# Three rounded weight blocks instead of four, a sixteenth weight slot, and quarters for the last block alone

**Profile.** The page is one execution under the profiler, slowest core; times in us unless marked ns, Lnnn a source line. Parts: engine busy times, 40 slices in busy tenths (PEclk is TensorE's granted clock), DMA queues, the critical chain, the costliest instruction groups (busy, mean ns, idle before and its releaser), DMA issues. The chain is left out here.

```text
span 913.6 us, 11499 instructions; the slowest of 8 cores (907.1 to 913.6 us)
## 1 busy us (share of the span) xinstructions
PE 874.0 (96%) x4665; PEld 727.3 (80%) x4665; DVE 678.3 (74%) x502; ACT 584.5 (64%) x515; POOL 27.5 (3%) x45
## 2 busy tenths in 40 slices
PE   8999999999999999999999999999999898899777
PEld 7999999999998777788888788888877776677555
DVE  5654554554556568798888798888789998999786
ACT  4644343443445676777777677777587786988674
POOL 1000000000000004000000000000000000000000
PEclk9999999999999999999999999999999999999999
DMA  8999975554553996999999999999999999999991
GB/s 255 334 330 337 298 245 190 191 190 146 189 185 139 257 311 218 303 330 339 333 334 333 337 334 335 338 335 335 336 336 334 334 339 320 337 339 338 328 314 59
DMA packets 39667, 262.99 MB, mean 288 GB/s; under 512 B 4688, under 2 KB 4960, under 8 KB 8992
## 3 DMA queue, kind: packets, MB, share of 16 engines
q1 hardware_dynamic: 38176, 257.40, 84.2%
q0 software_dynamic: 1440, 4.87, 2.0%
HBM read 260.55 MB, written 1.70 MB: 287 GB/s over the span
## 5 line engine op out<-in xcount | busy, mean ns | idle before, releaser
L726 DVE TENSOR_TENSOR wlo_sb<-raw_sb,whi_sb 128x2048 fp32r<-128x2048 f32 x239 | 544.2, 2294 | 176.4 <-ACT whi_sb L422 175.4
L422 ACT ACTIVATE whi_sb<-raw_sb 128x2048 fp32r<-128x2048 f32 x240 | 454.4, 1907 | 183.5 <-PE bank L1154 90.8
L1152 PE MATMUL bank<-whi_sb,xhi_sb 128*128 128x512 f32 x360 | 145.0, 403 | 2.0 <-DVE wlo_sb L726 1.0
L1153 PE MATMUL bank<-wlo_sb,xhi_sb 128*128 128x512 f32 x360 | 142.4, 395 | 0.0
L1154 PE MATMUL bank<-whi_sb,xlo_sb 128*128 128x512 f32 x360 | 142.1, 395 | 0.0
L1258 PE MATMUL bank<-xhi_sb,whi_sb 128*128 128x256 f32 x480 | 134.4, 280 | 1.7 <-DVE wlo_sb L726 1.7
L1259 PE MATMUL bank<-xlo_sb,whi_sb 128*128 128x256 f32 x480 | 134.0, 279 | 0.0
L1260 PE MATMUL bank<-xhi_sb,wlo_sb 128*128 128x256 f32 x480 | 134.0, 279 | 0.0
L1258 PEld LDWEIGHTS bank<-xhi_sb,whi_sb 128*128 128x128 f32 x480 | 90.1, 188 | 2.2 <-DVE wlo_sb L726 1.9
L1260 PEld LDWEIGHTS bank<-xhi_sb,wlo_sb 128*128 128x128 f32 x480 | 90.2, 188 | 0.0
L1259 PEld LDWEIGHTS bank<-xlo_sb,whi_sb 128*128 128x128 f32 x480 | 89.8, 187 | 0.3
(11 more groups left out here) (227 smaller groups left out, 954.8 us busy)
## 6 DMA issues: line engine op xcount, KB each, us to landing
raw_sb<-weights SPq DMA_DIRECT2D x239, 1024.0 KB, 22.0
raw_sb<-weights SPq DMA_DIRECT2D x20, 256.0 KB, 10.7
x_sb<-x SPq DMA_DIRECT2D x2, 512.0 KB, 5.7
z_sb<-norm_post POOLq DMA_DIRECT2D x2, 512.0 KB, 14.2
first_states_sb<-state POOLq DMA_DIRECT2D x1, 512.0 KB, 8.5
last_states_sb<-state POOLq DMA_DIRECT2D x1, 512.0 KB, 9.4
state_out<-first_states_sb POOLq DMA_DIRECT2D x1, 512.0 KB, 7.6
state_out<-last_states_sb POOLq DMA_DIRECT2D x1, 512.0 KB, 12.6
```

The lines of the kernel that those rows point to most:

```text
L422: act.activation(whi[:, n % NHI, 0:width(n)], raw[slot_of[n]][:, 0:width(n)], ACT.Copy).then_inc(w_hi, 1)
L726: dve.tensor_tensor(wlo[slot_of[n]][:, 0:width(n)], raw[slot_of[n]][:, 0:width(n)], whi[:, n % NHI, 0:width(n)].bitcast(F32), ALU.subtract ...
L1152: pe.matmul(out, hi, w[0], start=start, stop=False)
L1153: pe.matmul(out, hi, w[1], start=False, stop=False)
```

**Starting point.**

| what | value |
|---|---|
| time, median of 3 runs | 914.03 us (913.81 to 914.96) |
| profiled execution: its time, span of its slowest core | 915.66 us, 913.6 us |
| spans of the eight cores | 907.1 to 913.6 us |
| TensorE matmul busy | 874.0 us (96%) |
| VectorE busy | 678.3 us (74%) |
| ScalarE busy | 584.5 us (64%) |
| low split `wlo_sb`, VectorE L726 | 239 of 2294 ns |
| high split `whi_sb`, ScalarE L422 | 240 of 1907 ns |
| HBM read | 260.55 MB |

**Reference program.**

```python
def swiglu_ffn(x, w_gate, w_up, w_down):
    return (jax.nn.silu(x @ w_gate) * (x @ w_up)) @ w_down
...
        h = swiglu_ffn(rms_norm(x, norm_pre[i, 0]), ffn_w_gate[i, 0], ffn_w_up[i, 0], ffn_w_down[i, 0])
        x = x + 0.5 * rms_norm(h, norm_post[i, 0])
        hn = rms_norm(x, norm_pre[i, 1])
        if i % N_MIXERS == 0:
            h, st = gla_mixer(hn, s0, gla_w_in[j], gla_w_gate2[j], gla_b_gate[j], gla_norm[j], gla_w_out[j])
        else:
            h, st = sgu_mixer(hn, sgu_w_in[j], sgu_b_in[j], sgu_ln_g[j], sgu_ln_b[j],
                              sgu_w_s[j], sgu_b_s[j], sgu_w_out[j])
        x = x + rms_norm(h, norm_post[i, 1])
        h = swiglu_ffn(rms_norm(x, norm_pre[i, 2]), ffn_w_gate[i, 1], ffn_w_up[i, 1], ffn_w_down[i, 1])
        x = x + 0.5 * rms_norm(h, norm_post[i, 2])
```

**Change tried.** The number of slots in the ring goes from 15 to 16 and the number of `whi` buffers from 4 to 3; with them AHEAD goes from 3 to 2, so the splits that stood one block further ahead at the boundaries between stages are left out there and follow inside the stage. Of the four last blocks only the last comes in quarters; the other three are loaded and split whole.

```diff
@@ -30,8 +30,8 @@
 OWN = 64
 BANK = 512
 CHUNK = 2048
-RING = 15
-NHI = 4
+RING = 16
+NHI = 3
 AHEAD = NHI - 1
 RMS_EPS = 1e-6
 LN_EPS = 1e-5
@@ -125,7 +125,7 @@
     def width(n):
         return DK * RANK_ROWS if n == Z_CHUNK else CHUNK
 
-    PIECED = (0,) + tuple(range(COUNT - 4, COUNT))
+    PIECED = (0, COUNT - 1)
     PIECES = 4
     PIECE = CHUNK // PIECES
 
@@ -469,7 +469,6 @@
                         split_piece(0, q)
                     first_x_columns(1)
                     split(1)
-                    split(2)
                     return
                 if folded(b) and b < LAST:
                     act.wait_ge(*y_done(b, 1, 0))
@@ -481,7 +480,6 @@
                     x_columns(1, 0)
                     square_y(1, 1)
                     square_x(1, 0)
-                    split(chunk0[1] + 3)
                     x_columns(1, 1)
                     square_x(1, 1)
                     return
@@ -501,7 +499,6 @@
                     for h in range(2):
                         act.wait_ge(g_row_mm, 2 * (b + 1 - FIRST_SPREAD) + h + 1)
                         act.activation(z[:, 1, half(h)], GAIN_BANKS[h][:, :], ACT.Copy).then_inc(g_spread, 1)
-                split(chunk0[b] + 2)
 
             def ffn(b):
                 rows = PLAN[b][3]
@@ -658,7 +655,7 @@
                         act.activation(o_hi_buf[:, 4 * i + part:4 * i + 4:VT, :], turned_heads(i, part), ACT.Copy,
                                        scale=g_head[:, part:part + 1]).then_inc(o_hi, 1)
                 act.wait_ge(o_sq, HEADS)
-                ahead(14, 14)
+                ahead(14, 15)
 
             def sgu(b):
                 for m, (what, c, i) in enumerate(order_of["sgu"]):
@@ -1004,7 +999,7 @@
                                                  o_hi_buf[:, tiles, :].bitcast(F32), ALU.mult, ALU.subtract).then_inc(o_lo, 1)
                     update_states(2 * i)
                     update_states(2 * i + 1)
-                ahead(13, 14)
+                ahead(13, 15)
 
             def sgu(b):
                 dve.wait_ge(small_in, 16 * SMALL)
```

**Predicted.** The prediction took the load stream to set the end from about 365 us, with compute as the very end: 914.0 - 3.1 (sixteenth slot) + 1.7 (later last blocks) = 912.6 us, range 910.5 to 917.5 us.

**After the run.** Slower: a run takes 2.8% more time than it did.

The kernel with the change took 940.62 us, the kernel before beside it 914.50 us: 1.0278 of it, 95% interval 1.0255 to 1.0301, so 26 us slower. The profiled execution took 940.58 us, with spans of 935.3 to 938.5 us on the eight cores.

A forecast was written before the change was run, and what follows sets the result against it.

The forecast's parts named there:

- The attention and the boundaries keep their order closely enough that I count nothing there.: Attention stage and stage boundaries: operation order stays close enough to before, so no time was added to the sum.
- From about 365 us on the load stream sets the end: From about 365 us: loads set the end, DMA share 1.00 from 400 us; compute waits 14.5 us for landings.
- A slot is worth 3.1 us: Load stream: a sixteenth slot takes one more 1.05 MB block in idle DMA time; later blocks land 3.1 us earlier.
- The end is 1.7 us longer: Kernel end: TensorE reaches its last 7.7 us some 7.2 us after its restart instead of 5.5 us, 1.7 us later.
- its four terms: Kernel end: last activation 0.6 us after TensorE's restart, third-last block 1.9 us ScalarE, 2.3 us VectorE, second-last block 2.2 us.
- The rival: Last two stages: rounding waits for TensorE one block longer, 17 us, end about 918 us; slower by over 0.2%: chance 0.24.

**Why the prediction was wrong.**

The forecast was 912.6 us, 0.2% faster, with 917.5 us as the upper end; the kernel took 940.62 us against 914.50 us.

**The main cause.** It is the lost rounded buffer together with the shorter lookahead that it brings: these alone, with 15 slots and four blocks in quarters as before, made the kernel 1.0362 times as long (1.0329 to 1.0395) on a chip where the kernel before took 906.2 us, and the full change made it 1.0359 times as long (1.0344 to 1.0374) on one where it took 906.18 us. They act in two ways. First, the splits of the weight blocks are issued two blocks ahead instead of three, and ScalarE and VectorE work strictly in their program order. An operation that waits for TensorE is therefore reached with one block less in hand, and the next split stands behind it although its weights have landed. That place in the order alone, with four buffers and 15 slots kept, made the kernel 1.0250 times as long as before (1.0233 to 1.0268): 928.20 against 906.2 us. Second, a split waits longer for its buffer; that is the rest, about a third of the loss on that chip. The largest piece of it is the first boundary between stages, where a split that waits 6.49 us for its buffer stands ahead of the square of row tile 0; moved behind it, the full change took 933.18 instead of 939.58 us. The Trainium skill, in PSUM — Partial Sum Buffer, section Engine vs sequencer instructions, calls the queues of ScalarE, VectorE and GpSimd strictly first in, first out. The traces agree: with two ahead, ScalarE's split started at 817.15 us, right behind an activation that had waited 2.56 us.

On the chip of the result, with its slower loads, the two ways share the loss more evenly, since waiting for landings hid most of what the last stage lost. Of 24.0 us on one core 10.95 us had come by the end of the attention. On the faster chip the same mark came at 370.21 us with four buffers and three ahead, at 371.27 us with the order alone changed, and at 380.15 us with three buffers and two ahead, so nearly all of the 10.95 us needs the missing buffer. The other 13.1 us came behind the attention. No kernel with the order alone changed was run on that chip, so this division is read from marks and not measured as a time.

**The step that failed: "The attention and the boundaries keep their order closely enough that I count nothing there."** That put a term at nothing which measured 10.95 us by the end of the attention and, with the gating and the middle feed-forwards, 22.6 us before the last stage began. In the attention itself it held nearly while four buffers stayed: with only the order changed that stage took 90.4 us, with three ahead on the same chip 89.9 us. At the first boundary I did not ask what stands behind the split on its own engine. The small GpSimd power that follows the sum of squares of the first stage's result ran 6.2 us later for row tile 0 (281.32 to 287.54 us) and 8.2 us later for row tile 1 (288.48 to 296.63 us). TensorE idled for 5.14 us, and its granted clock then stood at 0.50 until 297 us, so that the attention took 94.6 instead of 89.9 us. The same omission, of what stands ahead of the splits, hid 2.5 us in each of the two middle feed-forwards, 6.7 us in the spatial gating, and the loss in the last stage.

**"From about 365 us on the load stream sets the end": right for before, wrong for the kernel that results.** ScalarE's 14.5 us of waits for landings late in the last stage were real slack for compute, and the forecast of a gain needed compute to lose less than that. It lost 22.6 us before the last stage began (the power behind the spatial gating's result ran at 795.76 instead of 773.14 us). After that no split waited for a landing. In the kernel before the loads set the end but not the length of the middle stages. That can be seen across chips: with quarters for the last block alone, on a chip with faster loads (343 against 336 GB/s for a core between 400 and 450 us), the second feed-forward took 144.05 us and the spatial gating 113.98 us, against 144.01 and 113.93 us of the kernel before on the first chip, and only the last stage fell by much, from 135.8 to 126.3 us. The DMA share of 1.00 from 400 us on, from which I argued, means that loads were always under way, as the next ones were asked for as soon as a slot came free; it does not say that somebody waited for them. The changed kernel had that share from 400 to 450 us too, at 335 GB/s, and on a chip on which the kernel before took 8.3 us less it took only 1.0 us less.

**A slot is worth 3.1 us: right in kind and not collected.** With 14 slots instead of 15 and nothing else changed the kernel was 1.0023 times as long (1.0010 to 1.0035): 2.1 us, or 0.9 to 3.2 us, paid in the last stage. That is the fifteenth slot, and 3.1 us lies at the upper end. In the changed kernel no split waited for a landing from 395 us on, so the sixteenth slot had nothing to shorten.

**The end is 1.7 us longer: the size was right, the cause was not.** From the second group of the last turning products (916.31 us after, 893.78 us before) to the power behind the last result it took 16.62 us after and 15.14 us before, 1.5 us more. I put this on the splits two ahead; but with three buffers, two ahead and four blocks in quarters the same stretch took 15.14 us, so two ahead alone costs nothing there and the three whole blocks are needed. With four buffers, three ahead and only the last block in quarters it took 16.79 us, though in that run two splits still waited for landings in this stretch, 1.06 and 0.29 us. Alone, the whole blocks changed the time by 1.0013 (0.9999 to 1.0026). The working was also a little off: its four terms (0.6, 1.9, 2.3 and 2.2 us) give 7.0 and not 7.2 us, and the last two blocks start at 900.33 us, which is 5.7 and not 5.5 us behind TensorE's restart, so it should have come to 1.3 us. That the number came near 1.5 us is in part luck.

**The rival, that compute falls behind because a rounded buffer comes free later, had the right direction, the wrong lever and too short a reach.** It priced that at 17 us in the last two stages, set it against the slack of 14.5 us, and came to 918 us. The price was near: on a chip with faster loads, with three buffers and two ahead alone, the last two stages took 120.5 and 135.7 us, 15.9 us more together than with three ahead. But the order alone, with four buffers, gave 14.7 us of that, and the rival left out the first boundary and the middle stages.

How much of the 22 us of the order each of the left-out boundary splits carries by itself was not separated, and the wait of 2.10 us near the end of the middle feed-forwards was read from the trace alone.

**What to carry to other kernels.**

How far ahead a software pipeline runs has two prices: the buffer, which delays the refill, and the place of the refill in an in-order engine's program, which decides what it stands behind and what stands behind it. Before a lookahead is shortened, list for every operation that waits on another engine the refills that come behind it, and for every refill that may wait the work that stands behind it. A DMA share of 1.00 shows that loads are under way, not that they set the time: that is shown by the waits that they end, and by a stage that keeps its length where loads are faster.

**What the runs showed of the hardware that I had not expected.**

Three chips ran the same kernel at 914.50, 906.2 and 906.18 us. By the marks of the kernel with quarters for the last block alone, run on the second of them, most of the difference lies in the one stage that waits for loads (135.8 and 126.3 us); a change that shifts the limit to compute is thus 1.0278 times as long on the first and 1.0359 on the third, at nearly the same time of its own. And an idle time of 5.14 us on TensorE cost more than itself: the granted clock was at 0.50 in the windows from 289 to 297 us, the lower of its two levels (1.2 GHz), and a 512-column product took 0.63 us there instead of 0.39 us. With the first boundary reordered, where TensorE's longest wait was 2.06 us, the clock stayed at 1.00 there.
